# Two loads exchanged and one split moved ahead of a sum of weights, in the opening of a two-model decoder kernel

**Profiler page.** How to read it: one execution, slowest core, us unless ns; L and a number is a source line. 1 busy time by engine, 2 the same in 40 slices (tenths; PEclk the granted TensorE clock), 3 DMA queues, 4 the chain that set the end, 5 groups by cost and what they waited for, 6 DMA issues and landing times.

```text
span 1580.6 us, 18701 instructions
## 1 busy us (share of the span) xinstructions
PE 1565.3 (99%) x7346; PEld 1296.4 (82%) x7346; DVE 1231.4 (78%) x1109; ACT 918.5 (58%) x1036; POOL 215.8 (14%) x271
## 2 busy tenths in 40 slices
PE   8999999999999999999999999999999999999998
PEld 6888888888888888888888888788888888888886
DVE  7878756678887988875677888777888777798785
ACT  6565555646555556555565665566556556665654
POOL 1132012011000113210201000131200002110000
PEclk9999999999999999999999999999999999999999
DMA  9978665558685678866556877661777665287762
GB/s 306 281 215 235 224 211 161 186 186 259 212 259 160 225 236 225 232 213 213 164 169 194 259 238 240 166 197 55 253 236 218 213 196 167 90 264 233 223 187 83
DMA packets 182415, 327.28 MB, mean 207 GB/s; under 512 B 13029, under 2 KB 77945, under 8 KB 182329
## 3 DMA queue, kind: packets, MB, share of 16 engines
q1 hardware_dynamic: 169064, 300.66, 57.0%
q0 software_dynamic: 12960, 24.94, 8.8%
q10 hardware_dynamic: 304, 0.50, 0.1%
HBM read 322.88 MB, written 2.88 MB: 206 GB/s over the span
## 4 chain that ended last, share of the span: by engine, by line
PE 90%; DMA 4%; DVE 2%; ACT 1%; issue 1%; POOL 1%; SPq 0%; POOLq 0%; DVEq 0%; ACTq 0%
PE pg L2271 19%; PE pg L2273 19%; PE pg L2272 19%; PE acc L2271 9%; PE acc L2273 9%; PE acc L2272 9%; DMA raw<-in_ffn_w_in 3%; PE pg L2392 1%; DVE wlo L1643 1%; PE pg L2284 1%; ACT whi L1108 1%; DMA raw<-in_w_in 1%; PE acc L2572 0%; PE acc L2554 0%; PE acc L2701 0%
## 5 line engine op out<-in xcount | busy, mean ns | idle before, releaser
L2271 PE MATMUL pg<-whi,xTh 128*128 128x512 f32 (+1 forms) x1096 | 436.5, 398 | 4.5 <-DVE wlo L1643 4.4
L2273 PE MATMUL pg<-whi,xTl 128*128 128x512 f32 (+1 forms) x1096 | 426.6, 389 | 0.0
L2272 PE MATMUL pg<-wlo,xTh 128*128 128x512 f32 (+1 forms) x1096 | 425.9, 389 | 0.0
L1643 DVE TENSOR_TENSOR wlo<-raw,whi 128x2048 fp32r<-128x2048 f32 x143 | 327.3, 2289 | 65.3 <-ACT whi L1108 64.7
L1108 ACT ACTIVATE whi<-raw 128x2048 fp32r<-128x2048 f32 x143 | 273.9, 1915 | 141.6 <-PE pg L2273 61.9
L1643 DVE TENSOR_TENSOR wlo<-work,whi 128x2048 fp32r<-128x2048 f32 x90 | 209.5, 2329 | 86.2 <-ACT whi L1108 86.0
L1108 ACT ACTIVATE whi<-work 128x2048 fp32r<-128x2048 f32 x90 | 172.6, 1918 | 131.5 <-PE pg L2273 56.8
L2271 PEld LDWEIGHTS pg<-whi,xTh 128*128 128x128 f32 x1096 | 206.2, 188 | 48.7 <-DVE wlo L1643 4.2
L1543 DVE TENSOR_TENSOR wlo<-raw,whi 128x2048 fp32r<-128x2048 f32 (+1 forms) x87 | 198.6, 2282 | 59.4 <-ACT whi L1020 59.1
L2273 PEld LDWEIGHTS pg<-whi,xTl 128*128 128x128 f32 x1096 | 205.9, 188 | 42.5
L2272 PEld LDWEIGHTS pg<-wlo,xTh 128*128 128x128 f32 x1096 | 206.3, 188 | 40.3 <-issue 1.0
(11 more groups left out here) (277 smaller groups left out, 1947.2 us busy)
## 6 DMA issues: line engine op xcount, KB each, us to landing
raw<-in_ffn_w_in SPq DMA_DIRECT2D x124, 512.0 KB, 5.3
raw<-in_ffn_w_out SPq DMA_DIRECT2D x88, 512.0 KB, 4.5
raw<-in_mix_w_in SPq DMA_DIRECT2D x64, 512.0 KB, 4.5
raw<-in_w_gate_up SPq DMA_DIRECT2D x64, 512.0 KB, 4.9
work<-in_ffn_w_in SPq DMA_DIRECT2D x48, 512.0 KB, 6.8
raw<-in_w_down SPq DMA_DIRECT2D x44, 512.0 KB, 4.3
work<-in_ffn_w_in POOLq DMA_DIRECT2D x24, 512.0 KB, 7.0
raw<-in_w_in SPq DMA_DIRECT2D x24, 512.0 KB, 4.9
```

What stands on the lines that cost most here:

```text
L1643: v.tensor_tensor(wlo[:, u % SLOTS, :], source, f32(whi[:, u % SLOTS, :]), ALU.subtract).then_inc(s.w_lo_ready, 1)
L2271: pe.matmul(dst, xh, wh, start=first and i == 0, stop=False, skip_group_check=onto)
L2272: pe.matmul(dst, xh, wl, start=False, stop=False, skip_group_check=onto)
L2273: mm = pe.matmul(dst, xl, wh, start=False, stop=last and i == len(pairs) - 1, skip_group_check=onto)
```

**Starting point.**

- median of 3 runs: 1582.8 us (1582.04 to 1583.08)
- time of the profiled execution: 1582.46 us
- its span: 1580.6 us
- TensorE busy: 1565.3 us (99%)
- VectorE busy: 1231.4 us (78%)
- ScalarE busy: 918.5 us (58%)
- granted clock of TensorE: 0.999

**Task.**

```python
D_MODEL, SEQ, D_FF = 1024, 256, 2816
def swiglu(x, w_in, w_out):
    gu = x @ w_in                       # w_in: 1024 x 5632, float32
    g, u = jnp.split(gu, 2, axis=-1)
    return (jax.nn.silu(g) * u) @ w_out
def first_block(x, ...):
    for l in range(DEPTH):
        x = x + 0.5 * swiglu(rms_norm(x, ffn1_norm[l]), ffn1_w_in[l], ffn1_w_out[l])
        x = x + mixer(rms_norm(x, mix_norm[l]), ...)
        x = x + 0.5 * swiglu(rms_norm(x, ffn2_norm[l]), ffn2_w_in[l], ffn2_w_out[l])
    return rms_norm(x, final_norm)
```

**Change tried.** In the first stage alone, the two loads of the gate block (unit 4) start ahead of the two loads of the upper block, and VectorE splits unit 4 ahead of the first sum. Since the sum now reads the slot of `raw` last, the load of unit 7 (`plain(2, 1)`), which goes to the same slot, waits for the sum. In the five other stages VectorE's first sum and the split of unit 4 keep their order; only the place of the call in the source changes.

```diff
@@ -668,14 +668,19 @@ loads, SyncE
                     else:
                         if rnd == 0:
                             sp.wait_ge(raw_landed[0], 64)
-                        up_block(i, 0, up_k0)
-                        gate_block(i, 0)
+                            gate_block(i, 0)
+                            up_block(i, 0, up_k0)
+                        else:
+                            up_block(i, 0, up_k0)
+                            gate_block(i, 0)
                     if i:
                         up_block(i, 1, up_k1)
                     plain(2 + i, 0)
                     gate_block(i, 1)
                     if i == 0:
                         up_block(i, 1, up_k1)
+                    if rnd == 0 and i == 0:
+                        sp.wait_ge(s.w_sum_ready, T1_AT)
                     plain(2 + i, 1)
@@ -1725,6 +1730,7 @@ VectorE, start
                     form(0)
                     form(1)
                     form(2)
+                    loaded_lo(SUM_UNITS[0][0])
                     first_sum(0)
                 else:
                     joined_operand()
@@ -1738,9 +1744,11 @@
                     form(2)
                     form_lo_part(1)
                     first_sum(0)
+                    loaded_lo(SUM_UNITS[0][0])
                 for i in range(GROUPS):
                     qa, qb = PLAIN_UNITS[2 + i]
-                    loaded_lo(SUM_UNITS[i][0])
+                    if i:
+                        loaded_lo(SUM_UNITS[i][0])
                     if i == 0:
                         if start:
                             form_lo_part(0)
```

**Predicted.** TensorE, at 99% elsewhere, was taken as bounded by VectorE's splits of units 4 and 5. A 2.2 us longer second wait less 0.7 us gave 1582.8 + 1.5, a little given back: 1584.1 us, between 1582.6 and 1585.6.

**Outcome.** Change in run time: +0.20%.

| | before | after |
|---|---|---|
| median | 1582.78 us (16 runs, 1582.04 to 1583.24) | 1585.76 us (16 runs, 1585.09 to 1587.15) |
| ratio | | 1.0020, 95% interval 1.0012 to 1.0028 |
| profiled execution, its span | 1582.46 us, 1580.6 us | 1585.34 us, 1583.5 us |
| TensorE, busy | 1565.3 us | 1566.2 us |
| TensorE, granted clock over the span | 0.999 | 0.998 |

The change made the kernel 3.0 us slower. The prediction had 1584.1 us: the right direction, and 1.3 us of the 3.0.

A forecast was written before the change was run, and what follows sets the result against it.

The forecast's parts named there:

- the earlier gate block is worth only the little that ScalarE waited for it: First stage: ScalarE is busy with form 2 until about 28.07 us; the gate block's load held it only 0.35 us more.
- TensorE's first wait shrinks by 0.7 us: Unit 4's split ends near 32.3 us instead of 33.0, so TensorE's 1.78 us wait for it shrinks by about 0.7 us.
- VectorE loses the time in which it used to do the sum: VectorE idles from 27.41 to 30.0 us; unit 5's split ends near 38.9 us instead of 37.4, TensorE's second wait grows 2.2 us.
- VectorE makes its delay good by the split of unit 7, while TensorE's shift stays: VectorE recovers in its 1.28 us of idle before unit 7's split; TensorE's net 1.5 us shift stays to the end.
- TensorE has no slack: After unit 5, the next rounding on the weights' chain, unit 10, waits for TensorE itself, so its shift cannot be recovered.
- 0.2 us off as given back: At the end of the sum 1582.8 + 1.5, a little was said to be given back, making 1584.1 us.
- the second wait costs its own length and no more: At unit 5, TensorE's second wait grows by 2.2 us against 0.7 us of earlier start, net +1.5 us.
- a late load of unit 7 could make it slower still, 1586.2 us: Unit 7's load, held for the sum, makes its split 1.5 us late and TensorE wait a third time; slower overall 0.09.

**Why the prediction had the waits right and missed the clock.**

A unit is 1 MB of weights; VectorE's split of a unit makes the low part for which TensorE's matmuls on it wait. The main cause: splitting unit 4 ahead of the first sum makes VectorE idle until ScalarE has rounded unit 4, so the split of unit 5 comes 1.3 us late, and the wait that this gives TensorE (3.64 us, before 1.47 us) is followed by a fall of TensorE's clock to 1.2 GHz for 3.4 us, which costs 1.6 us more. 1.3 + 1.6 = 2.9 us, as much as the spans of the two profiled executions differ (1580.6 and 1583.5 us), and the medians are 2.98 us apart (1585.76 and 1582.78 us, ratio 1.0020, 1.0012 to 1.0028). The prediction had 1584.1 us. Its steps, one by one:

- That the earlier gate block is worth only the little that ScalarE waited for it: right. Before, ScalarE began unit 4 at 28.42 us after 0.35 us of waiting for the DMA; after, at 27.85 us with no wait. With the loads exchanged and nothing else the kernel took 1582.85 us (ratio 0.9999, 0.9990 to 1.0007).
- That TensorE's first wait shrinks by 0.7 us: right, 1.78 to 0.98 us (0.80 us).
- That VectorE loses the time in which it used to do the sum, and that the split of unit 5 is 1.5 us late: right, with 1.29 us in the trace (35.10 to 36.39 us). With the new order of VectorE and the old order of the loads, all of the loss was there, 1586.41 us. With the sum moved behind the split of unit 5, the second wait was 1.98 us instead of 3.64 us, so it is VectorE's chain that sets it.
- That VectorE makes its delay good by the split of unit 7, while TensorE's shift stays: right for the change. VectorE starts that split at 42.99 us (before 43.06 us), and the span is 2.9 us longer, as much as TensorE is late at 57 us. Whether such a shift is carried to the end was tried at full clock: the kernel before with 13 matmuls put in ahead of unit 5, for 2.95 us, was 2.05 us slower, and with 6, for 1.36 us, 0.3 us. In their traces about 1.0 us of the lateness goes at a single wait near 1066 us, and that wait also goes with 14 tiny matmuls, which make TensorE no later (0.6 us faster in the median; 0.95 us gained at that place in the trace). With 0.6 us taken off, 2.7 us and 1.0 us remain. But the change with its second wait filled with matmuls, 1.44 us late at unit 5, made up another 0.7 us at a wait near 134 us, and was no slower than before. The change still waits at both places, 0.58 us and 0.58 us (before 0.69 and 0.79 us), and keeps its 2.9 us. The reason given, that TensorE has no slack, is too strong: part of a shift can be taken up by a later wait. All these medians have intervals of 1.4 us to either side. The prediction's own sum is 1582.8 + 1.5 = 1584.3 us; it took 0.2 us off as given back, from no row, and no run shows that the change gave it back.
- That the second wait costs its own length and no more: wrong, and this is the step that failed. The prediction added up the two waits, +2.2 and -0.7 us, had no term for the clock, and so took TensorE to go on at the pace it had. In the trace of the change the granted clock is 0.50 from about 40.2 to 43.6 us, a matmul of 128x512 starts every 0.43 us instead of every 0.23 us, and 1.30 us late at unit 5 has become 2.93 us late at the first product of the sums. The same change with 14 matmuls of throw-away work in the wait keeps the clock at 1.00 and took 1583.06 us; with 14 tiny ones instead, which leave TensorE idle for 2.21 us of the wait, the clock falls and it took 1584.56 us. In their traces unit 5 starts at the same time, and the first product of the sums comes 1.58 us later with the tiny ones (57.44 for 55.86 us): that is the clock. The medians agree, 1.50 us apart, or 1.80 us with each taken against the kernel before of its own series, but with intervals of 1.4 us to either side and runs of the second that seem partly to have kept the clock, they only support it, and their closeness to 1.6 us is in part luck.
- That a late load of unit 7 could make it slower still, 1586.2 us: this didn't come about. (The terms that the prediction names, 1.5 us twice, give 1585.8 us.) In the change the load starts at 34.31 us instead of 33.01 us and no wait follows it. The measured 1585.76 us lies near that figure only because of the clock. A third wait does come when the load is held longer: with the sum moved behind the split of unit 5 the load started at 40.23 us, the DMA's share fell to 0.28 from 38 to 42 us, TensorE waited 1.27 us for unit 7, and that kernel took 1586.25 us.

The Trainium skill, TensorE: Matmul & The Clock Gate, Part 1: The HAM clock gate, says that TensorE's clock has two levels, 1.2 and 2.4 GHz, and that one matmul of 512 columns starts every 426.7 ns at the lower and every 215.7 ns at the upper. By that page, the trace agrees at the lower level (0.43 us); at the upper it measures 0.227 us, and that is what the sums here use. The Trainium skill, TensorE: Matmul & The Clock Gate, Terms, puts the penalty of a throttled time at half of it where the clock is halved. That would be 1.7 us for the 3.4 us at half speed, an estimate from the page; the trace has 1.63 us.

What stays open: the spread of the change's 16 runs (1585.09 to 1587.15 us) is wider than that of before (1582.04 to 1583.24 us). In two profiled executions with a wait of the same length, 3.64 us in the change and 3.67 us with VectorE's new order alone, the clock was down for 3.4 us and for 6.8 us. The granted clock over the span points the same way: it is 0.998 in the nine fastest of the 16 runs, and 0.997 in five of the seven slowest. That the length of the fall makes the spread is likely but not shown, as each kernel has one trace. It also stays open why the wait near 134 us went in one execution and not in the others.

**What to carry to other kernels.**

When a reordering lengthens a wait of TensorE, price the wait twice: by its length, and by the matmuls that run at half clock behind it if the wait is longer than those that the trace shows to be harmless. Moving a step that waits for another engine ahead of one that could run at once saves its consumer at most the length of the step, and costs everything behind it the idle time: here 0.9 us earlier at unit 4 against 1.3 us later at unit 5. And a kernel with throw-away instructions needs a control with the same number of instructions that do next to nothing, as here 14 tiny matmuls moved the median by 0.6 us (less than its interval) and took a wait of 0.79 us out of the trace.

**What the runs showed of the hardware.**

- The fall of TensorE's clock: it stayed at 1.00 behind waits of 1.78 and 1.47 us with 3 us of matmuls between them, and in the run with 6 added matmuls behind 1.91 and 1.47 us. It fell to 0.50 behind waits of 0.98 and 3.64 us, 1.63 and 3.67 us, 1.01 and 1.98 us, and 0.97 and 2.21 us, the last with 14 tiny matmuls ahead of the 2.21 us. The waits of 0.99 and 0.49 us, with 14 matmuls of 128x512 ahead of the second, kept it at 1.00. In the change it fell 1.4 us after TensorE had started again, with the tiny matmuls at the start, and with VectorE's new order alone 0.7 us before the start. So the total of the waits doesn't order them (3.25 us kept the clock, 2.99 us didn't).
- Added instructions can move the time far from where they stand: with 14 tiny matmuls at 36 us a load of instructions fell at 1053 to 1054 us instead of 1059 to 1060 us, and a wait of 0.79 us at 1066 us was gone. All five kernels with added matmuls lack that wait and all five without have it (0.50 to 0.82 us); that the load of instructions is the link isn't shown. The Trainium skill, Runtime: NRT & Kernel Launch, Terms, says that each engine's instruction memory is refilled in blocks of 16 KiB. By that page, the profile before agrees, with 58 packets for 0.95 MB on that queue, about 16 KB each.
